# RWKV mixer: odd pairs' 64x64 products moved to the crossed quarters of TensorE, with new PSUM banks and a new order of the work around them

### What does this kernel compute?

```python
def step(S, inp):                     # one token of the scan over T = 256
    r_t, w_t, k_t, v_t, a_t, b_t = inp        # a = -kk, b = kk * a
    sa = jnp.einsum('bhvk,bhk->bhv', S, a_t)
    S = S * w_t[:, :, None, :] + sa[..., None] * b_t[:, :, None, :] + v_t[..., None] * k_t[:, :, None, :]
    return S, jnp.einsum('bhvk,bhk->bhv', S, r_t)
...
y = group_norm_per_head(y) * lnx_w + lnx_b
return (y + sum(r * k * r_k) * v) * g
...
h = h + concatenate([y_rwkv, y_nsa]) @ w_out        # then the feed-forward part
```

### Which lines change?

Every product of a 64x64 block was placed so that a head's half of the rows wrote the same half of the output partitions. Now the odd pairs' products of most groups (`by_quarter`) write the other half, into a second bank beside that of the even pairs; copies and masks take both banks in one instruction. `grow_xt` and `from_state` stay as they were (`by_head`). Both groups of `grow_xt` share one bank. One product of `products` is done twice, once crossed and once not. The decay of the state moves from a TensorE product with a unit matrix to a VectorE multiplication (`hold_state`), and the keys' turn takes the decay in its unit matrix (`held_eye`). Token turns and the compressor's steps are spread differently over the levels, and VectorE's and ScalarE's split of the first four output-weight tiles moves from the levels to the chain of states. One split of an input-weight tile moves from the end of the first block's feed-forward part to behind its sums.

```diff
+        def by_parity(x):
+            return x.rearrange("p (z x) v -> p x z v", x=2)
+        def crossed(hs, x):
+            return slice(HD - hs.start, P - hs.start) if x else hs
+        def two_banks(a, c0, n, z):
+            return ps[:, a:a + 2, c0:c0 + n].rearrange("p x (z v) -> p x z v", z=z)
+        JOIN_BANKS, TOKEN_BANKS, TERM_BANK, SA_BANKS, STATE_BANKS, Y_BANKS = (0, 4), 2, 6, 0, 4, 2
...
-            def eye_of(c, j, hs):
-                return C("ident")[hs, hs]
+            def by_quarter(bank, lhs, rhs, chunks, col=0, start=True, stop=True):
+                for at, c in enumerate(chunks):
+                    for y in range(PAIRS // 2):
+                        cs = slice(col + (2 * at + y) * HD, col + (2 * at + y + 1) * HD)
+                        for x in range(2):
+                            j = 2 * y + x
+                            for h, hs in halves():
+                                mm = pe.matmul(ps[crossed(hs, x), bank + x, cs], lhs(c, j)[hs], rhs(c, j, hs),
+                                               start=start and (stop or (at == 0 and y == 0)), stop=stop,
+                                               skip_group_check=True)
+                return mm
+            def held_of(c, j, hs):
+                return held_eye[hs, c * PAIRS + j, :]
...
             def products(c):
-                x, y, z = ((0, 1, 2), (4, 5, 6))[c % 2]
+                a, b = c % 2 * 5, 2 + c % 2
                 ts = slice(c * CHUNK, (c + 1) * CHUNK)
+                for y in range(PAIRS // 2):
+                    for w, lhs in enumerate((bb, key_raw)):
+                        at = w * SEQ + y * P
+                        for x in range(2):
+                            j = 2 * y + x
+                            for h, hs in halves():
+                                pe.matmul(ps[crossed(hs, x), a + x, at:at + P].rearrange("p (x t) -> p x t", x=2),
+                                          lhs[hs, j, ts], ar[hs, :, j, ts], start=True, stop=True,
+                                          skip_group_check=True)
+                if c > 0:
+                    pe.wait_ge(S("products_masked"), 2 * c - 1)
                 for j in range(PAIRS):
-                    for lhs, bank in ((bb, x), (key_raw, y)):
+                    at = P + j * HD
+                    for h, hs in halves():
+                        pe.matmul(ps[hs, b, at:at + HD], bb[hs, j, ts], ar[hs, 0, j, ts], start=True, stop=True,
+                                  skip_group_check=True)
+                for y in range(PAIRS // 2):
+                    for x in range(2):
+                        j = 2 * y + x
                         for h, hs in halves():
-                            pe.matmul(ps[hs, bank, j * P:(j + 1) * P].rearrange("p (x t) -> p x t", x=2),
-                                      lhs[hs, j, ts], ar[hs, :, j, ts], start=True, stop=True)
-                    for h, hs in halves():
-                        mm = pe.matmul(ps[hs, z, j * HD:(j + 1) * HD], ar[hs, 0, j, ts], bb[hs, j, ts],
-                                       start=True, stop=True)
+                            mm = pe.matmul(ps[crossed(hs, x), b + x, y * HD:(y + 1) * HD], ar[hs, 0, j, ts],
+                                           bb[hs, j, ts], start=True, stop=True, skip_group_check=True)
                 mm.then_inc(S("products_ready"), 1)
...
-                by_head(bank, lhs, rhs, PAIR[p]).then_inc(S("tokens_made"), 1)
+                by_quarter(bank, lhs, rhs, PAIR[p]).then_inc(S("tokens_made"), 1)
             def turn_tokens(bank, src, p):
-                by_token(bank, lambda c, j: chunk_of(src, c, j), eye_of, p)
+                by_token(bank, lambda c, j: chunk_of(src, c, j), held_of, p)
...
@@ -1177,12 +1222,12 @@
             products(0)
             pe.wait_ge(S("nsa_max"), UNITS)
             products(1)
-            pe.wait_ge(S("products_masked"), 1)
-            products(2)
             pe.wait_ge(S("nsa_out_kept"), UNITS)
             hidden(0)
+            pe.wait_ge(S("products_masked"), 2)
+            products(2)
             hidden(1)
-            pe.wait_ge(S("products_masked"), 2)
+            pe.wait_ge(S("products_masked"), 4)
             products(3)
...
             def joined(m, level):
                 if level == 1:
-                    pe.wait_ge(S("products_masked"), 2 * m + 2)
+                    pe.wait_ge(S("products_masked"), 6 + 2 * m)
                 else:
                     pe.wait_ge(S(f"xi_grown_{m}"), level - 1)
-                by_head((3, 6)[m], lambda c, j: wtb[:, c * PAIRS + j, 0:HD], lambda c, j, hs: xi[hs, c * PAIRS + j, :],
-                        PAIR[m]).then_inc(S(f"joins_{m}"), 1)
+                by_quarter(JOIN_BANKS[m], lambda c, j: wtb[:, c * PAIRS + j, 0:HD],
+                           lambda c, j, hs: xi[hs, c * PAIRS + j, :], PAIR[m]).then_inc(S(f"joins_{m}"), 1)
             def grow_xi(m, level):
                 pe.wait_ge(S(f"join_kept_{m}"), level)
-                if level == 1:
-                    pe.wait_ge(S("products_masked"), m + 3)
-                else:
+                if level > 1:
                     pe.wait_ge(S(f"xt_grown_{m}"), level - 1)
-                by_head((0, 4)[m], lambda c, j: xt[:, c * PAIRS + j, :], lambda c, j, hs: pb[hs, c * PAIRS + j, :],
-                        PAIR[m]).then_inc(S(f"xi_terms_{m}"), 1)
+                by_quarter(JOIN_BANKS[m], lambda c, j: xt[:, c * PAIRS + j, :],
+                           lambda c, j, hs: pb[hs, c * PAIRS + j, :], PAIR[m]).then_inc(S(f"xi_terms_{m}"), 1)
             def grow_xt(m, level):
                 pe.wait_ge(S(f"join_kept_{m}"), level)
-                if level == 1:
-                    pe.wait_ge(S("products_masked"), m + 3)
+                if m == 0 and level == 1:
+                    pe.wait_ge(S("products_masked"), 8)
+                elif m == 0:
+                    pe.wait_ge(S("xt_grown_1"), level - 1)
                 else:
+                    pe.wait_ge(S("xt_grown_0"), level)
+                if level > 1:
                     pe.wait_ge(S(f"xt_grown_{m}"), level - 1)
-                by_head((1, 5)[m], lambda c, j: pb[:, c * PAIRS + j, :], lambda c, j, hs: xt[hs, c * PAIRS + j, :],
+                by_head(TERM_BANK, lambda c, j: pb[:, c * PAIRS + j, :], lambda c, j, hs: xt[hs, c * PAIRS + j, :],
                         PAIR[m]).then_inc(S(f"xt_terms_{m}"), 1)
...
             def from_state(c):
                 pe.wait_ge(S("state_grown"), c)
-                by_head((3, 6, 0)[c - 1], lambda c, j: chunk_of(ar[:, 0], c, j),
-                        lambda c, j, hs: states[hs, c - 1, j, :], (c,)).then_inc(S("taken_terms"), 1)
+                by_head(SA_BANKS, lambda c, j: chunk_of(ar[:, 0], c, j),
+                        lambda c, j, hs: states[hs, c - 1, j, :], (c,), SEQ).then_inc(S("taken_terms"), 1)
             def sa_of(c):
                 if c > 0:
-                    pe.wait_ge(S("taken_kept"), c)
-                by_head((0, 4)[c // 2], lambda c, j: xt[:, c * PAIRS + j, :],
-                        lambda c, j, hs: kav[hs, c * PAIRS + j, :], (c,), (c % 2) * SEQ).then_inc(S("sa_terms"), 1)
+                    pe.wait_ge(S("taken_kept"), 2 * c - 1)
+                by_quarter(SA_BANKS, lambda c, j: xt[:, c * PAIRS + j, :],
+                           lambda c, j, hs: kav[hs, c * PAIRS + j, :], (c,), (c % 2) * P).then_inc(S("sa_terms"), 1)
             def state_ahead(c):
                 if c > 0:
                     pe.wait_ge(S("state_grown"), c)
-                    by_head(1, lambda c, j: C("eye64"), lambda c, j, hs: states[hs, c - 1, j, :], (c,), (c % 2) * SEQ,
-                            start=True, stop=False)
-                by_head(1, lambda c, j: k_tok[:, c * PAIRS + j, :], lambda c, j, hs: v_tok[hs, c * PAIRS + j, :], (c,),
-                        (c % 2) * SEQ, start=(c == 0), stop=False)
+                by_quarter(STATE_BANKS, lambda c, j: k_tok[:, c * PAIRS + j, :],
+                           lambda c, j, hs: v_tok[hs, c * PAIRS + j, :], (c,), (c % 2) * P, stop=False)
             def state_after(c):
                 pe.wait_ge(S("sa_kept"), c + 1)
-                by_head(1, lambda c, j: b_tok[:, c * PAIRS + j, :], lambda c, j, hs: sa[hs, c * PAIRS + j, :], (c,),
-                        (c % 2) * SEQ, start=False).then_inc(S("state_terms"), 1)
+                by_quarter(STATE_BANKS, lambda c, j: b_tok[:, c * PAIRS + j, :],
+                           lambda c, j, hs: sa[hs, c * PAIRS + j, :], (c,), (c % 2) * P, start=False)\
+                    .then_inc(S("state_terms"), 1)
...
+                def from_tokens(x, opening, lhs, rhs, last):
+                    for c in chunks:
+                        for y in range(PAIRS // 2):
+                            n = c * PAIRS + 2 * y + x
+                            for h, hs in halves():
+                                mm = pe.matmul(ps[crossed(hs, x), Y_BANKS + x, at(c, y)], lhs[hs, n, :],
```

(210 more changed lines are left out.)

173 lines of the change are left out of this document (54 added, 119 removed).

### What did one profiled run look like?

The page is one execution under the profiler, slowest core; times in us unless marked ns, Lnnn a source line. Parts: engine busy times, 40 slices in busy tenths (PEclk is TensorE's granted clock), DMA queues, the critical chain, the costliest instruction groups (busy, mean ns, idle before and its releaser), DMA issues.

```text
span 733.6 us, 15364 instructions
## 1 busy us (share of the span) xinstructions
PE 712.6 (97%) x6074; PEld 623.5 (85%) x6074; DVE 522.1 (71%) x954; ACT 417.5 (57%) x738; POOL 15.8 (2%) x23
## 2 busy tenths in 40 slices
PE   6999999999999999998999999999999999999996
PEld 5877878988888888897888898898988888888886
DVE  4574557678999994448667975465579998995456
ACT  5554555665766664337887653342576666665342
POOL 0000000110000000000000000000020000000000
PEclk9999999999999999999999999999999999999999
DMA  6531332446765555552443333311245655555531
GB/s 237 213 138 58 115 115 66 164 157 233 265 239 174 194 203 172 197 189 73 175 170 116 116 116 117 117 62 60 71 156 183 220 176 179 203 190 179 197 140 58
DMA packets 16738, 113.78 MB, mean 155 GB/s; under 512 B 2000, under 2 KB 2128, under 8 KB 3632
## 3 DMA queue, kind: packets, MB, share of 16 engines
q1 hardware_dynamic: 15984, 109.22, 42.1%
q0 software_dynamic: 704, 3.85, 1.5%
HBM read 112.01 MB, written 1.05 MB: 154 GB/s over the span
## 4 chain that ended last, share of the span: by engine, by line
PE 89%; DVE 5%; ACT 3%; issue 2%; DMA 1%; DVEq 0%; SPq 0%; ACTq 0%
PE ps L606 22%; PE ps L608 11%; PE ps L668 8%; PE ps L581 8%; PE ps L583 7%; PE ps L582 7%; PE ps L991 6%; PE ps L670 4%; ACT w_hi L1473 1%; PE ps L1141 1%; DVE w_lo L1956 1%; PE ps L813 1%; PE ps L1058 1%; DMA vec<-in_vecs 1%; DVE acts L2158 1%
## 5 line engine op out<-in xcount | busy, mean ns | idle before, releaser
L1956 DVE TENSOR_TENSOR w_lo<-ring,w_hi 128x1024 fp32r<-128x1024 f32 x193 | 235.3, 1222 | 91.9 <-ACT w_hi L1473 90.4
L1473 ACT ACTIVATE w_hi<-ring 128x1024 fp32r<-128x1024 f32 x193 | 203.1, 1055 | 107.8 <-PE ps L670 51.5
L606 PE MATMUL ps<-acts,w_hi 128*128 128x512 f32 x704 | 246.6, 393 | 0.7 <-ACT act_in L1626 0.7
L608 PE MATMUL ps<-acts,w_lo 128*128 128x256 f32 x704 | 197.4, 280 | 0.0
L606 PEld LDWEIGHTS ps<-acts,w_hi 128*128 128x128 f32 x704 | 132.2, 188 | 31.6 <-DVE acts L2158 1.9
L581 PE MATMUL ps<-acts,w_hi 128*128 128x256 f32 (+1 forms) x456 | 137.0, 300 | 0.9 <-DVE acts L1964 0.4
L608 PEld LDWEIGHTS ps<-acts,w_lo 128*128 128x128 f32 x704 | 132.3, 188 | 0.1
L583 PE MATMUL ps<-acts,w_lo 128*128 128x256 f32 (+1 forms) x456 | 129.6, 284 | 0.0
L582 PE MATMUL ps<-acts,w_hi 128*128 128x256 f32 (+1 forms) x456 | 129.2, 283 | 0.0
L581 PEld LDWEIGHTS ps<-acts,w_hi 128*128 128x128 f32 x456 | 86.0, 189 | 12.7 <-issue 9.1
L668 PE MATMUL ps<-hid,w_hi 128*128 (+1 forms) x272 | 94.4, 391 | 0.0
(11 more groups left out here) (381 smaller groups left out, 977.8 us busy)
## 6 DMA issues: line engine op xcount, KB each, us to landing
ring<-in_weights SPq DMA_DIRECT2D x101, 1024.0 KB, 4.8
res<-in_xT SPq DMA_DIRECT2D x2, 544.0 KB, 4.3
ring<-in_weights SPq DMA_DIRECT2D x2, 512.0 KB, 4.8
cst<-in_consts POOLq DMA_DIRECT2D x1, 1024.0 KB, 5.2
out_features<-yT SPq DMA_DIRECT2D x4, 256.0 KB, 2.2
cst<-in_consts POOLq DMA_DIRECT2D x1, 945.5 KB, 4.9
vec<-in_vecs POOLq DMA_DIRECT2D x1, 677.0 KB, 4.2
cst<-in_consts POOLq DMA_DIRECT2D x1, 656.0 KB, 9.7
```

The source lines that it names most:

```text
L606: pe.matmul(ps[:, bank, :].rearrange("p (x t) -> p x t", x=2), w_hi[:, slot, k, :], acts[:, :, at, 0:SEQ], start=(k == 0), stop=(k == KT - ...
L608: return pe.matmul(ps[:, bank, 0:SEQ], w_lo[:, slot, k, :], act_hi[:, at, 0:SEQ], start=False, stop=(k == KT - 1), skip_group_check=True)
L1473: act.activation(w_hi[:, t % SLOTS].rearrange("p k c -> p (k c)"), ring[:, b % RING, half].rearrange("p k c -> p (k c)"), ACT.Copy)\
L1956: dve.tensor_tensor(w_lo[:, t % SLOTS].rearrange("p k c -> p (k c)"), ring[:, b % RING, half].rearrange("p k c -> p (k c)"), w_hi[:, t % S ...
```

### How fast was the old version?

| what | before |
|---|---|
| time, median of 3 runs | 737.4 us (736.31 to 741.37) |
| the profiled execution: its time, its span | 735.47 us, 733.6 us |
| busy share of the span: PE, PEld, DVE, ACT | 97%, 85%, 71%, 57% |
| chain that ended last: PE, DVE, ACT, issue | 89%, 5%, 3%, 2% |
| granted TensorE clock, mean | 0.999 |

### What happened to the run time?

The edit saved 1.3% of the run time.

The changed kernel takes 729.68 us (median of 4 runs, 729.26 to 729.80) beside 738.17 us for the kernel before (4 runs, 736.31 to 741.37). The ratio is 0.9874, with a 95% interval of 0.9844 to 0.9903, so it is faster by 1.3%. The kernel before varies with its mean granted clock: in 26 further runs those at 0.999 took 736.0 to 736.2 us, those at 0.994 took 737.7 to 739.7 and those at 0.989 and 0.990 took 741.6 to 742.9, and its profiled execution, at 0.999, lies 2.7 us under its median.

A forecast was written before the change was run, and what follows sets the result against it. TensorE was taken as the bound. Savings of 12 us in levels, 2 in products, 3 in states and outputs, less 3 in levels and 2 to 3 for splits, made about 11.5 us: 726 us, range 719 to 738.

The forecast's parts named there:

- the cause of the gain: 64x64 groups: spread over all four array quarters, a group of 32 instructions takes about 0.47 us instead of 0.94.
- largest term: Levels: 25 of 35 groups save 0.47 us each, about 12 us, before 3 us given back.
- the rival: 64x64 groups: 29 ns is the least in any quarter, no group shrinks, 5 us extra, 742 us; no separate chance.
- copies and to the shared bank: Levels: waiting for copies of 0.73 us and more, and both grow_xt sharing a bank, give back 3 us.
- The products: Products before the levels: about 2 us saved, held up by VectorE's masks.
- States, outputs and splits: After the levels: states and outputs save 3 us; moved splits, 1.17 us each on VectorE, take 2 to 3 back.

### Why was the prediction right, and where it was not?

The forecast was 726 us, with 719 to 738 as the range, and the kernel takes 729.7 us; before the change it took 738.2. The direction, the cause of the gain and the range held. The sum did not hold in its largest term, and that the total came out so near is in part luck.

By the two profiled executions the change saves 6.0 us (spans of 733.6 and 727.6 us), of which the levels gave 2.7, the products 2.1, the stretch ahead of the mixer 0.9 and the states and outputs 0.3. The other 2.5 us of the measured 8.5 are in no stage: the profiled execution of the kernel before took 735.47 us at a mean granted clock of 0.999, and its median is 738.17; at 0.994 it took 737.7 to 739.7 us, while the changed kernel stayed at 729.3 to 729.8 us at 0.992 to 0.998. Where the kernel before loses that time no trace shows.

**The main cause.** The crossing, that is, the odd pairs' 64x64 products moved to the other two quarters of the array, makes the gain. With it undone, and the new order, banks and splits kept, the kernel took 738.0 us, as before the change (ratio 0.9997, 0.9976 to 1.0019). The forecast read from the kernel before that a product with four narrow column tiles, 58 ns for 256 columns, was twice as fast per column as the 64x64 groups on two quarters, 29 ns for 64, and expected the same of four quarters. That was right: a group of 32 instructions takes 0.46 us instead of 0.94, and the rival, that 29 ns is the least between two instructions whatever quarter they use, fell with it. The Trainium skill's page "TensorEngine Tiling (Array Packing)", under "Key Properties", says that different tiles can load and multiply in parallel, and the trace agrees, with 14.6 ns for a load and a product on four quarters.

**The levels: the term that was mis-sized.** In the levels, where the triangular inverse is grown and tokens are turned, lie 35 groups of 32 small instructions. The forecast counted 25 of them at 0.47 us saved, about 12 us, and 3 us given back to copies and to the shared bank, 9 us net. The profiled levels went from 44.2 to 41.5 us, 2.7 us. Where did the rest go? Not to the copies: in the levels TensorE waited for the other engines for 0.5 us in all. It was idle for 5.7 us (1.8 before) in seven stalls that the profile calls issue, with no other engine to wait for, each at the edge of a block of 256 instructions and each ended 1.2 to 1.4 us after the next 16 KB of instructions had landed. In these levels no two blocks began to move closer than 3.5 us apart; 128 loads and 128 products took 3.74 us before and take 1.87 us now. That is the wait that the change ran into. Then the granted clock fell to 1.2 GHz at 484.7 us, after two stretches in which TensorE had been busy for 3.11 and 4.35 of 5 us, and 5.7 us of the levels ran at half speed, which is 2.8 us more for the same work. Of the 12 us that the groups should save, 9 are missing. The stalls count for more here than their idle time, as the last product before each stands as busy for 0.2 us in which none follows it: from start to start they take 7.2 us, beside 2.2 before. So 5.0 us are the added stalls, 2.8 us the clock, 0.5 us the waits for other engines, and under 1 us these readings leave open.

That the supply of instructions and not TensorE's work holds the levels back was tested from two sides. Twice the columns in the eight groups that turn tokens, with as many instructions, cost nothing with the crossing (729.4 us) and 6.2 us without it (744.3 beside 738.0). And with those groups replaced by two short products each, which leaves the tokens out and takes 420 instructions but only some 0.3 us of work from the levels, the kernel took 726.2 us, 3.5 us less. The clock has a part in both: with the doubled columns the stalls shrank by 1.2 us only and the clock did not fall in the levels; with the short products the levels are 5.8 us shorter, of which 3.0 are the stalls, and the clock fell behind them, where the states took 1.9 us more. With the groups replaced by as few but longer products the kernel took 730.2 us: 2.8 us less of stalls against some 4.1 us of added work.

**What the lower clock costs the whole kernel** is not shown. The four runs of the changed kernel had mean clocks of 0.992 to 0.998 and took 729.80 to 729.26 us. With the doubled columns the clock did not fall in the levels and the time was the same, but then TensorE also had 2.8 us more work. Some of the low clock costs nothing: in the profiled execution it was at the lower level from 723.6 us to the end as well, behind TensorE's last product, which had ended at 721.3.

**The products** were to save 2 us and saved 2.1 (10.97 to 8.83 us): with the crossing undone they took 13.06 us, so the crossing is worth 4.2 us there, and all else takes 2.1 back; the doubled product alone, four times 0.47 us in that trace, comes to 1.9.

**States, outputs and splits** were forecast at 3 us saved and 2 to 3 lost; the states gained 0.9 us up to the first output part, and the stretch behind lost 0.6. The net is of the size forecast; whether the splits cost what was put down for them was not tried alone.

**Not foreseen** was 0.9 us ahead of the mixer: in the traces of the kernels with the change its products start 0.6 to 1.4 us earlier. The split of an input tile that moved is the part of the change that lies there, but it was not run alone.

### What carries over to other kernels?

When many small instructions get faster, work out the time of 256 of them and set it beside the closest distance of two instruction blocks in the trace (about 3.5 us in these levels, 3.2 us at the least in any trace of this case). Where it falls below that, as the 1.87 us did here, part of the saving in the array goes again at the blocks' edges, and fewer instructions can give it back (3.5 us here). Stalls that a profile calls issue, and that end at one place of a count of 256 instructions, are the sign of it. A test that adds work without instructions, such as more columns in each, shows which limit rules: here it cost nothing with the crossing and 6.2 us without. Read the granted clock beside it: the levels lost 2.8 us to the lower clock as well, and with each of these tests it fell at another place or not at all.

### What did the runs show of the hardware?

- Four quarters with 64x64 float32 products take a load and a product every 14.6 ns, two take 29.2 ns; with 128 columns it is 27 ns (8 instructions in 0.22 us in the products) and 54.6 ns.
- TensorE's instruction blocks of 16 KB took 0.9 to 1.2 us to move in the levels, and a block's first product ran 1.2 to 1.4 us after it had landed where TensorE stood waiting. The longest stall (1.4 us idle, at 462.4 us) has the latest block: it began to move 2.7 us after TensorE had entered the block before it, where about 1.3 us was usual, while weights moved at 250 to 400 GB/s from 459 to 462 us. That the weights hold the instructions up was not tried.
- The place where the clock fell moved with small edits: 484.7 us in the changed kernel, 487.7 us with the short products, nowhere in the stage with the doubled columns, and twice, at 465.5 and 486.0 us, with the few long products.
